# First attention turn behind the last wide tile, and later attention steps shifted, in a hybrid-decoder step on eight cores

## The chip, the cores and the metric

One Trainium2 chip, all 8 of its cores, one launch. The time is the device time in microseconds of the slowest core, as the median of several executions. Every core runs the same program on its own 64 prompt positions (with the positions before them that it needs) and on one of the eight decode requests. No core talks to another; each reads all the weights from HBM itself.

## The reference, cut to what matters

One decoder layer: a projection `z = h @ w_in` whose columns feed three mixers, their joined output times `w_out`, and a gated feed-forward part with a short causal convolution.

```python
h = rmsnorm(x, norm1)
z = h @ w_in
au, av, bq, bk, bv, cq, ck, cv, co, ci, cf = jnp.split(z, IN_OFFSETS, axis=-1)
a_out, a_vrows = chunk_mlp(gelu(au), gelu(av), a_v_gain, a_spatial_w, a_spatial_b)   # A: 4 groups x 128
q = rmsnorm(bq...); k = rmsnorm(bk...)                                               # B: 16 heads of 64
b_out = sink_attn(q, k, v, bias, valid, sink)                                        #    window of 128
ch, C1, n1, m1 = mlstm(cq, ck, cv, ci + bias, cf + bias)                             # C: 4 heads, state 64 x 128
c_out = rmsnorm(ch, c_h_gain) * sigmoid(co)
x = x + concat([a_out, b_out, c_out]) @ w_out
f, new_buf = conv_ffn(rmsnorm(x, norm2), w_up, ffn_conv_w, ffn_conv_b, w_down, conv_buf)
x = x + f
```

Sizes: model width 2048, prompt 512, feed-forward width 5632, all in float32.

## The kernel before, in words

**Weights come in units.** The 178 units of 1 MB (128 partitions x 2048 floats) hold w_in (0 to 29), w_out (30 to 45) and the feed-forward weights (46 to 177). `load` in the sync block (L476) issues them in order, each into one of 14 places in SBUF: `ring` (5), `ring_e` (4), `ring_h` (3), `ring_x` (1), `ring_o` (1). A load waits (L473) on the semaphore `half_used`, which TensorE raises after each half unit, until the place is free. The four `ring_e` places lie over the tokens that only the wide tiles read. They can be filled only when the last wide tile, unit 17 (`("cv", 3)`), is done: this is `EARLY_DONE`. The `ring` place that unit 23 takes is freed at the same moment, so units 23 to 27 are all released by the end of unit 17. The three `ring_h` places, and a `ring` place, are freed by the end of unit 21, the last of the av tiles, which are units 18 to 21 (units 31 to 34).

**Each half unit is split in two.** ScalarE rounds it to a narrower form (`w_hi`, L920), VectorE takes the rest (`low_ring`..., L1225), and TensorE multiplies with both. `w_hi` has 6 places, so ScalarE runs at most 6 halves ahead of TensorE. Tile units (`ck`, `cv`, `bk`, `bv`, `av`) have the weights as the stationary operand (L549 to L559); `ck` and `cv` are wide, since they multiply all 516 rows. The units of `bq`, `cq`, `co`, `au`, w_out and the feed-forward part stream the weights past 70 tokens (L574, L578).

**Small steps between the halves.** The mixers' small operations are cut into steps, and `PE_STEPS`, `ACT_STEPS` and `DVE_STEPS` say behind which (unit, half) each engine does a step. The steps that matter here: `turn0`/`turn1` (16 transposes of the attention probabilities, L764 and L765; ScalarE copies two of the four results, L1075 and L1076, VectorE the other two, L1220), `out0`/`out1` (probabilities times values, L776, copied into `mix` by VectorE), `group1` (turns the second four query tiles, L613, once VectorE's `q_scale1` has made `q_scaled`), `scores1` (the second heads' scores, L745, which wait on `b_read` until VectorE has copied `out0`), `q_sum1`, `q_root1`, `q_scale1` (the norm of those queries: VectorE, ScalarE, VectorE), `read_...` (VectorE takes a tile out of PSUM), `values0`/`values1`, `c_outer`, `s_scores` (other small products). Last, `mix_b`/`mix_c` and `split_b`/`split_c` make the two halves of the mixed rows for w_out; `mix_lo` counts the parts that are split.

The lines that wait, in short:

```python
if load_after[u]:
    sp.wait_ge(s("half_used"), load_after[u])      # L473, ahead of the load of unit u
...
if g < 2:
    pe.wait_ge(s("q_scaled"), g + 1)               # step group0, group1
...
if i:
    pe.wait_ge(s("b_read"), 1)                     # step scores1
...
pe.wait_ge(s("prob"), i + 1)                       # step turn0, turn1
```

Of the kernel before, what the change touches and what calls it, by code (L numbers as in the profile page):

```python
# [118 lines left out]
def hybrid_layer(nc, io):  # L119
# [51 lines left out]
    mix_lo = r_mix.take("mix_lo", [P, KC, NT], F32R)  # L171
# [14 lines left out]
    v_diag = Region(r_z.at, r_z.end - r_z.at).take("v_diag", [P, 4, P])  # L186
# [83 lines left out]
    a_wm = rv.take("a_wm", [P, 4, 2, NT])  # L270
# [36 lines left out]
    def s(name):  # L307

        if name not in sems:
            sems[name] = ctx.enter_context(nc.semaphore(name))  # L310
        return sems[name]
# [95 lines left out]
    def store(eng, dst, src):  # L407
# [8 lines left out]
                (10, 1): ["keys", "group0"], (12, 1): ["cq_turn", "scores0"], (13, 1): ["c_scores"], (15, 1): ["v_own"],  # L416
                (16, 1): ["turn0"], (17, 0): ["out0", "group1"], (17, 1): ["scores1"], (18, 1): ["values0", "c_outer", "s_scores"],
                (20, 1): ["values1"], (21, 1): ["c_sums", "c_state", "c_sample"], (22, 1): ["s_turn"],
                (23, 1): ["c_norm", "turn1"], (25, 1): ["out1", "s_out", "group2"], (27, 1): ["v_turn"], (30, 1): ["group3"],
                (31, 1): ["v_mix"]}  # L420
    ACT_STEPS = {(5, 0): ["norm"], (5, 1): ["gates"], (6, 1): ["k_square"], (8, 0): ["gates_log", "k_root"], (9, 0): ["gates_exp"],
                 (11, 0): ["group0"], (12, 1): ["q_root0"], (13, 0): ["decays", "bias"], (14, 0): ["cq_tok"], (16, 1): ["scores0"],
                 (18, 0): ["v_own"], (19, 0): ["group1", "turn0"], (19, 1): ["q_root1"],
                 (21, 1): ["scores1", "values0", "s_scores"], (23, 1): ["values1"], (24, 1): ["v_gelu", "c_sums", "c_state"],
                 (25, 1): ["c_square"], (26, 1): ["c_root", "turn1"], (28, 0): ["group2"], (28, 1): ["co_sig", "mix_b"],
                 (29, 0): ["mix_c"], (30, 1): ["v_square0"], (31, 0): ["v_square1"], (31, 1): ["group3"], (33, 0): ["u_gelu"],
                 (35, 0): ["mix_a"]}
    DVE_STEPS = {(5, 0): ["norm", "read_ck0", "read_ck1", "read_cv0"], (6, 0): ["read_bk0", "gates"], (7, 1): ["rs_tok"],
                 (8, 0): ["gate_rows", "k_norm"], (11, 0): ["read_cv1", "g_scale", "q_sum0"], (12, 0): ["q_scale0", "rows_out"],
# [4 lines left out]
                 (22, 0): ["read_av2"], (22, 1): ["s_prob", "ones"], (23, 0): ["read_av3"], (24, 1): ["c_sample", "s_turn"],  # L434
                 (26, 1): ["c_norm", "turn1", "a_wm"], (27, 1): ["out1", "s_out"], (28, 1): ["mix_c", "split_b"],
                 (29, 0): ["split_c"], (31, 1): ["v_scale"], (33, 1): ["v_mix"], (34, 0): ["split_a"]}

# [68 lines left out]
    def _(pe):  # L506
# [333 lines left out]
        for i, (g, q) in enumerate(OUT_ORDER):  # L840
# [8 lines left out]
            if i == 3:  # L849
                pe.wait_ge(s("au_gelu"), 1)  # L850
            pe.wait_ge(s("mix_lo"), (3, 1, 1, 2)[q])
            out = ps[0:NT, OUT_BANK[g], :]
# [362 lines left out]
    def _(dve):  # L1215
# [119 lines left out]
        def split_mixed(n, tiles):  # L1335
            dve.wait_ge(s("mix_hi"), n)
            tt(mix_lo[:, tiles, :], mix[:, tiles, :], mix_hi[:, tiles, :].bitcast(F32), SUB).then_inc(s("mix_lo"), 1)

        def step(name):
# [5 lines left out]
            if name == "split_b":  # L1345
                split_mixed(1, slice(4, 12))
            if name == "split_c":
                split_mixed(2, slice(12, 16))
            if name == "split_a":
# [486 lines left out]
```

## Time and profile before

| | us |
|---|---|
| median of the runs (3) | 644.57 |
| lowest, highest | 644.14, 646.26 |
| the profiled execution | 645.34 |
| its span on core 6, the slowest | 643.9 |
| spans of the eight cores | 636.3 (core 0, the fastest) to 643.9 |
| TensorE busy (matmul) | 613.2 (95%) |
| VectorE busy | 561.3 (87%) |
| ScalarE busy | 485.9 (75%) |
| mean DMA rate | 305 GB/s |

The profiled execution's own time is 1.4 us above its slowest span (what lies around the first and last instruction) and 0.8 us above the median. The shares of busy time are averages over stages with different limits: what limits a stage is read from what waits in it.

### The profile page before, as it was taken

The page shows a single profiled execution, that of the slowest core. Times are in us where ns is not written, and L with a number is a line of the kernel's source. Part 1 is how long each engine was busy: PE and PEld are TensorE (multiplying, and loading weights), DVE is VectorE, ACT ScalarE, POOL GpSimd, SP SyncE. Part 2 cuts the span into 40 slices and gives each one's busy share as a digit, 9 for nine tenths or more (in the row PEclk, how much of TensorE's full clock was granted, in tenths as well). Part 3 has the DMA queues.
Part 4 walks back from the last instruction along what each step waited for, and adds up shares of the span by engine and source line. Part 5 has one row for each costly group of instructions (what it writes and reads, how often), then busy time and mean ns, then how long its engine had stood idle before and what let it go on. Part 6 is the DMA issues. An engine that isn't in the chain of part 4 may idle for free.

```text
span 643.9 us, 11033 instructions; the slowest of 8 cores (636.3 to 643.9 us)
## 1 busy us (share of the span) xinstructions
PE 613.2 (95%) x3157; PEld 417.1 (65%) x3157; DVE 561.3 (87%) x820; ACT 485.9 (75%) x697; POOL 23.4 (4%) x52
## 2 busy tenths in 40 slices
PE   2999999999999999889999999999999999999996
PEld 2997989689966666446666666666666666555553
DVE  2888887968898979799999999999999998888896
ACT  4962674647489867798888888888888888777873
POOL 0000000000000000000000000000000000010010
PEclk9999998999999999899999999999999999999998
DMA  8982684739999999999999999999999999999982
GB/s 200 348 288 97 233 262 154 235 135 313 334 344 346 325 340 338 345 364 333 342 346 345 340 330 337 349 345 337 341 333 341 348 340 345 332 345 341 344 296 75
DMA packets 28756, 196.15 MB, mean 305 GB/s; under 512 B 3501, under 2 KB 3765, under 8 KB 5589
## 3 DMA queue, kind: packets, MB, share of 16 engines
q1 hardware_dynamic: 27156, 191.81, 87.5%
q10 hardware_dynamic: 1543, 3.65, 1.8%
q8 instruction: 28, 0.46, 0.3%
q14 instruction: 29, 0.24, 0.2%
HBM read 194.14 MB, written 1.30 MB: 304 GB/s over the span
## 4 chain that ended last, share of the span: by engine, by line
PE 74%; DMA 13%; SPq 4%; DVE 3%; ACT 3%; issue 2%; DVEq 0%; POOL 0%; ACTq 0%; POOLq 0%
PE ps L574 35%; PE ps L578 18%; DMA ring_o<-units 6%; DMA ring_e<-units 5%; PE ps L552 4%; SPq L476 3%; PE ps L549 3%; PE ps L559 2%; PE ps L520 2%; DMA x<-x 2%; PE ps L557 1%; ACT w_hi L920 1%; PE ps L522 1%; PE ps L526 1%; DVE low_ring L1225 1%
## 5 line engine op out<-in xcount | busy, mean ns | idle before, releaser
L1225 DVE TENSOR_TENSOR low_ring<-ring,w_hi 128x1024 fp32r<-128x1024 f32 x148 | 174.5, 1218 | 13.9 <-ACT w_hi L920 13.3
L920 ACT ACTIVATE w_hi<-ring 128x1024 fp32r<-128x1024 f32 x148 | 149.6, 1050 | 37.7 <-PE ps L559 19.3
L574 PE MATMUL ps<-w_hi,h_hi 128*70 128x512 f32 x352 | 139.3, 396 | 2.3 <-ACT w_hi L920 2.3
L574 PE MATMUL ps<-w_hi,h_lo 128*70 128x512 f32 x352 | 138.9, 395 | 0.0
L1225 DVE TENSOR_TENSOR low_ring_e<-ring_e,w_hi 128x1024 fp32r<-128x1024 f32 x90 | 105.8, 1220 | 10.4 <-ACT w_hi L920 10.2
L920 ACT ACTIVATE w_hi<-ring_e 128x1024 fp32r<-128x1024 f32 x90 | 90.6, 1050 | 13.2 <-PE ps L578 5.1
L1225 DVE TENSOR_TENSOR low_ring_h<-ring_h,w_hi 128x1024 fp32r<-128x1024 f32 x66 | 77.6, 1219 | 5.9 <-ACT w_hi L920 5.8
L574 PE MATMUL ps<-w_hi,gate_hi 128*70 128x512 f32 x176 | 70.8, 402 | 4.5 <-DVE gate_lo L1610 2.3
L574 PEld LDWEIGHTS ps<-w_hi,h_hi 128*70 128x70 f32 x352 | 49.3, 140 | 34.7 <-issue 3.3
L574 PEld LDWEIGHTS ps<-w_hi,h_lo 128*70 128x70 f32 x352 | 49.3, 140 | 32.2 <-issue 0.6
L574 PE MATMUL ps<-w_hi,gate_lo 128*70 128x512 f32 x176 | 69.7, 396 | 0.0
L920 ACT ACTIVATE w_hi<-ring_h 128x1024 fp32r<-128x1024 f32 x66 | 65.6, 1047 | 3.9 <-DMA ring_h<-units 3.9
L552 PE MATMUL ps<-h_side,w_hi 128*128 128x396 f32 x160 | 42.5, 350 | 0.0
L1598 DVE SCALAR_TENSOR_TENSOR conv<-zp,param,conv 128x68 f32<-128x68 f32 x176 | 39.0, 283 | 2.3
L578 PE MATMUL ps<-low_ring,h_hi 128*70 128x512 f32 x128 | 40.4, 397 | 0.0
L574 PEld LDWEIGHTS ps<-w_hi,gate_hi 128*70 128x70 f32 x176 | 24.8, 141 | 20.3 <-issue 6.5
L920 ACT ACTIVATE w_hi<-ring_x 128x1024 fp32r<-128x1024 f32 x28 | 28.4, 1050 | 11.2 <-PE ps L559 7.1
L1225 DVE TENSOR_TENSOR low_ring_x<-ring_x,w_hi 128x1024 fp32r<-128x1024 f32 x28 | 33.1, 1218 | 1.8 <-ACT w_hi L920 1.8
L574 PEld LDWEIGHTS ps<-w_hi,gate_lo 128*70 128x70 f32 x176 | 24.9, 142 | 14.3 <-issue 0.6
L1137 ACT ACTIVATE z_tok<-ps,small 70x512 f32<-70x512 f32 x22 | 15.0, 681 | 22.1 <-PE ps L578 22.1
L1156 ACT ACTIVATE conv<-zp,param 128x68 f32<-128x68 f32 x88 | 31.6, 431 | 0.0
L1208 POOL COPY zp<-param 128x8 f32<-128x8 f32 x22 | 14.9, 679 | 455.0 <-ACT zp L1146 455.0
(322 smaller groups left out, 1026.8 us busy)
## 6 DMA issues: line engine op xcount, KB each, us to landing
ring<-units SPq DMA_DIRECT2D x74, 1024.0 KB, 16.9
ring_e<-units SPq DMA_DIRECT2D x45, 1024.0 KB, 18.7
ring_h<-units SPq DMA_DIRECT2D x33, 1024.0 KB, 21.1
ring_x<-units SPq DMA_DIRECT2D x14, 1024.0 KB, 16.6
ring_o<-units SPq DMA_DIRECT2D x10, 1024.0 KB, 22.0
x<-x SPq DMA_DIRECT2D x3, 1032.0 KB, 14.3
param<-param ACTq DMA_DIRECT2D x1, 1187.0 KB, 11.0
x<-x SPq DMA_DIRECT2D x2, 516.0 KB, 8.1
```

Source lines behind the costliest of these rows:

```text
L476: sp.dma_start(raw(u), io["units"][u]).then_inc(unit_in[place_of[u]], 16)
L520: pe.matmul(ps[:, bank(u), 0:S0], w, h_early[:, k, i, :], start=(k == 0 and i == 0), stop=False, skip_group_check=True)
L549: pe.matmul(ps[:, bank(u), 0:S0], w, h_early[:, k, part, :], start=(k == 0 and part == 0), stop=False, skip_group_check=True)
L552: pe.matmul(side_out(u)[:, 0:2 * NS], w, h_side[:, k, :, :], start=(k == 0), stop=False, skip_group_check=True)
L574: pe.matmul(to, tokens(k, part), upper[:, i * cols:(i + 1) * cols], start=(start and part == 0), stop=False, skip_group_check=True)
L578: mm = pe.matmul(to, tokens(k, 0), lower[:, i * cols:(i + 1) * cols], start=False, stop=stop, skip_group_check=True)
L920: nc.scalar.activation(split_at(n, half)[0], raw(n)[:, half * HALF:(half + 1) * HALF], ACT.Copy).then_inc(s("w_hi"), 1)
L1137: nc.scalar.activation(z_tok[:, g % 2, :], ps[0:NT, g % 2, :], ACT.Copy, scale=small[:, 6:7]).then_inc(s("z_tok"), 1)
L1156: nc.scalar.activation(conv[:, g % 2, i, b, :], zp[:, g % 2, i, b, HALO:NT], ACT.Identity, scale=taps[:, GJ * g + b, i, 2:3], bias=taps[:, ...
L1208: nc.gpsimd.tensor_copy(z[:, :, :, QN:QN + 2], conv_state[:, GJ * g:GJ * g + GJ, :, :].rearrange("p b i w -> p i b w"))\
L1225: tt(lower, raw(n)[:, half * HALF:(half + 1) * HALF], upper.bitcast(F32), SUB).then_inc(s("w_lo"), 1)
L1598: o = stt(out=c, in0=zp[:, g % 2, i, b, w:w + ND], scalar=taps[:, GJ * g + b, i, w:w + 1], in1=c, op0=MULT, op1=ADD)
```

## The change

Only the tables of steps change, and with them the numbers that the split of the mixed rows is waited for by. On TensorE `turn0` moves from behind unit 16 to behind unit 17, the last wide tile, and `out0` from the middle of unit 17 to behind unit 18; `values0`, `c_outer` and `s_scores` go from behind 18 to behind 19, `s_turn` and `c_norm` stand together behind 23, `turn1` behind 24, `out1`, `s_out` and `group2` behind 26. ScalarE and VectorE move their parts accordingly. The C part of the mixed rows (tiles 12 to 15) is rounded and split ahead of the B part (tiles 4 to 11).

```diff
-                (16, 1): ["turn0"], (17, 0): ["out0", "group1"], (17, 1): ["scores1"], (18, 1): ["values0", "c_outer", "s_scores"],
-                (20, 1): ["values1"], (21, 1): ["c_sums", "c_state", "c_sample"], (22, 1): ["s_turn"],
-                (23, 1): ["c_norm", "turn1"], (25, 1): ["out1", "s_out", "group2"], (27, 1): ["v_turn"], (30, 1): ["group3"],
+                (17, 0): ["group1"], (17, 1): ["turn0"], (18, 1): ["out0", "scores1"], (19, 1): ["values0", "c_outer", "s_scores"],
+                (20, 1): ["values1"], (21, 1): ["c_sums", "c_state", "c_sample"], (23, 1): ["s_turn", "c_norm"],
+                (24, 1): ["turn1"], (26, 1): ["out1", "s_out", "group2"], (27, 1): ["v_turn"], (30, 1): ["group3"],
...
-            pe.wait_ge(s("mix_lo"), (3, 1, 1, 2)[q])
+            pe.wait_ge(s("mix_lo"), (3, 2, 2, 1)[q])
...
             if name == "split_b":
-                split_mixed(1, slice(4, 12))
+                split_mixed(2, slice(4, 12))
             if name == "split_c":
-                split_mixed(2, slice(12, 16))
+                split_mixed(1, slice(12, 16))
```

**VectorE around unit 17, after the change.** `low_ring` are the low halves of the weights, `q_ms` and `z_bq` the query norm (`q_sum1`, `q_scale1`), `bq` is `group1`, `cv` and `sums` read the last wide tile, `p_t` the turned probabilities.

```order
 L1225 TENSOR_TENSOR low_ring<-ring,w_hi 128x1024 x4
+L1364 TENSOR_REDUCE q_ms<-q_sq 70x8
+L1225 TENSOR_TENSOR low_ring<-ring,w_hi 128x1024 x2
+L1368 RECIPROCAL q_ms<-q_ms 70x8
+L1370 TENSOR_TENSOR z_bq<-z_bq,q_ms 70x512
+L1225 TENSOR_TENSOR low_ring_x<-ring_x,w_hi 128x1024
+L1306 TENSOR_SCALAR bq<-ps,param 128x280
+L1289 TENSOR_TENSOR cv<-ps,rs_55 128x318
+L1220 COPY sums<-ps 128x198
+L1294 TENSOR_TENSOR sums<-sums,ps 128x198
+L1296 TENSOR_TENSOR cv<-sums,rs_55 128x198
 L1220 COPY p_t<-ps 128x132
```

The four copies of `p_t` that began in front of `q_sum1` now come behind the read of `cv`, and the copy of `mix` (`out0`) that stood in front of `bq` is no longer there.

**TensorE in the middle of unit 17, before** (L557 and L559 are the tile's low products, L776 is `out0`, L613 is `group1`, L549 begins the tile's second half):

```order
L557 MATMUL ps<-h_early,low_ring 128x318
L559 MATMUL ps<-h_side,low_ring 128x198
L776 MATMUL ps<-p_t,v_keys 64x264 [waits p_t_act,p_t_dve,v_keys]
L776 MATMUL ps<-p_t,v_keys 64x264 x3
L613 MATMUL ps<-first,z_bq 128x70 [waits q_scaled]
L613 MATMUL ps<-first,z_bq 128x70 x3
L549 MATMUL ps<-h_early,w_hi 128x318 [waits w_hi]
```

After the change `group1` stands there alone; the 16 transposes of `turn0`, which stood in front of the tile, are behind it.

**TensorE behind unit 18, the first av tile, after the change** (L745 is `scores1`):

```order
L559 MATMUL ps<-h_side,low_ring 128x198 [waits w_lo]
L559 MATMUL ps<-h_side,low_ring 128x198 x7
L776 MATMUL ps<-p_t,v_keys 64x264 [waits p_t_act,p_t_dve,v_keys]
L776 MATMUL ps<-p_t,v_keys 64x264 x3
L745 MATMUL ps<-bkv,bq 66x194 [waits b_read,group_read]
L745 MATMUL ps<-bkv,bq 66x194 x7
```

`scores1` has moved from the end of unit 17 to directly behind `out0`, whose copy by VectorE it waits for.

## Rows read from the trace of the kernel before

**Rows 1.** Windows, core 6: us, length, busy by engine, granted clock, DMA share, GB/s.

```profile
136.00:144.00 8.00, 7.21 (x56) 7.00 (x58) 3.29 (x6) 0.85 (x2) 0.72 (x1) 1.00 0.00 0
144.00:146.00 2.00, 2.00 (x16) 1.70 (x13) 1.79 (x4) 0.30 (x1) 1.35 (x1) 1.00 0.11 25
146.00:300.00 154.00, 148.50 (x786) 100.57 (x785) 134.88 (x196) 120.44 (x181) 1.54 (x4) 0.99 1.00 341
300.00:500.00 200.00, 200.00 (x903) 121.81 (x902) 188.88 (x263) 171.08 (x238) 8.93 (x24) 1.00 1.00 340
500.00:620.00 120.00, 115.44 (x513) 68.18 (x512) 105.84 (x148) 97.63 (x135) 9.25 (x14) 1.00 1.00 342
```

**Rows 2.** Who waited for whom, ScalarE, 500 to 640 us: total, times, longest.

```profile
ACT w_hi L920 <- DMA ring<-units: 6.2, 8, 1.1
```

**Rows 3.** The chain of waits, two successive half units of the feed-forward part.

```profile
289.00 0.93 PE ps L574 x4
...
290.38 0.93 PE ps L574 x4
```

**Rows 4.** Timeline, the loads' queue: start us, length, line, what.

```profile
143.64 3.35 SPq L476 DMA_DIRECT2D ring_e<-units  x4
...
167.08 0.33 SPq L476 DMA_DIRECT2D ring<-units  x1
```

**Rows 5.** Line L476, the one load issued at 161.6 us (unit 30).

```profile
DMA to landing us min/median/max: 12.8/12.8/12.8
```

**Rows 6.** Timeline, TensorE, around unit 17 and at the end of unit 21.

```profile
127.81 0.22 PE L764 MATMUL ps<-first,sx 66*128 66x66 f32 x1
...
128.74 0.54 PE L549 MATMUL ps<-h_early,w_hi 128*128 128x318 f32 x2
...
134.72 1.11 PE L776 MATMUL ps<-p_t,v_keys 128*64 128x264 f32 x8
136.79 0.44 PE L613 MATMUL ps<-first,z_bq 70*128 70x70 f32 x4 [0.96 <-DVE z_bq L1370]
...
143.08 1.53 PE L745 MATMUL ps<-bkv,bq 64*66 64x194 f32 x16
...
166.83 3.70 PE L697 MATMUL ps<-decay,v_tok 128*128 128x70 f32 x32
```

**Rows 7.** Timeline, VectorE, in the same stretch.

```profile
131.99 0.89 DVE L1220 COPY p_t<-ps 128x132 f32<-128x132 f32 x4
132.80 0.68 DVE L1364 TENSOR_REDUCE q_ms<-q_sq 70x8 f32<-70x512 f32 x1
...
135.96 0.69 DVE L1370 TENSOR_TENSOR z_bq<-z_bq,q_ms 70x512 f32<-70x512 f32 x1
...
137.70 0.42 DVE L1220 COPY mix<-ps 128x264 f32<-128x264 f32 x1
```

**Rows 8.** Timeline, ScalarE, in the same stretch.

```profile
131.08 0.26 ACT L1075 ACTIVATE p_t<-ps 128x132 f32<-128x132 f32 x1
...
131.72 1.07 ACT L920 ACTIVATE w_hi<-ring 128x1024 fp32r<-128x1024 f32 x1
133.55 1.28 ACT L1054 ACT_TABLE_LOAD   x1 [0.76 <-DVE q_ms L1364]
```

**Rows 9.** Timeline, VectorE, the read of the first av tile, first and last piece.

```profile
151.58 0.35 DVE L1220 COPY sums<-ps 128x198 f32<-128x198 f32 x1
...
152.50 0.37 DVE L1300 TENSOR_TENSOR av<-sums,rs 128x198 f32<-128x198 f32 x1
```

**Rows 10.** Windows, core 0, then core 6 (three): columns as in the first group.

```profile
92.00:102.00 10.00, 10.00 (x75) 9.39 (x74) 7.07 (x18) 4.12 (x5) 0.00 (x0) 1.00 0.28 81
...
92.00:102.00 10.00, 10.00 (x58) 9.38 (x57) 7.92 (x16) 3.42 (x4) 0.00 (x0) 0.83 0.37 123
...
256.00:266.00 10.00, 7.73 (x27) 4.18 (x26) 7.59 (x11) 5.51 (x8) 0.00 (x0) 0.83 1.00 351
274.00:284.00 10.00, 7.08 (x34) 3.99 (x33) 9.74 (x14) 9.12 (x13) 0.00 (x0) 1.00 0.99 342
```

More of the change, by code:

```diff
@@ L422, in hybrid_layer @@
                  (11, 0): ["group0"], (12, 1): ["q_root0"], (13, 0): ["decays", "bias"], (14, 0): ["cq_tok"], (16, 1): ["scores0"],
[L423 to L426, printed above, removed]
+                 (18, 0): ["v_own"], (19, 0): ["group1"], (19, 1): ["q_root1"], (20, 0): ["turn0"],
+                 (22, 0): ["scores1", "values0", "s_scores"], (23, 1): ["values1"], (24, 1): ["v_gelu", "c_sums", "c_state"],
+                 (25, 1): ["c_square"], (26, 1): ["c_root"], (27, 0): ["turn1"], (28, 0): ["group2"], (29, 0): ["co_sig", "mix_c"],
+                 (29, 1): ["mix_b"], (30, 1): ["v_square0"], (31, 0): ["v_square1"], (31, 1): ["group3"], (33, 0): ["u_gelu"],
                  (35, 0): ["mix_a"]}
@@ L430, in hybrid_layer @@
                  (12, 1): ["decay"], (13, 0): ["read_cv2", "group0", "keys"], (14, 1): ["read_bv0", "cq_read", "scores0"],
[3 rows of a table removed]
-                 (22, 0): ["read_av2"], (22, 1): ["s_prob", "ones"], (23, 0): ["read_av3"], (24, 1): ["c_sample", "s_turn"],
-                 (26, 1): ["c_norm", "turn1", "a_wm"], (27, 1): ["out1", "s_out"], (28, 1): ["mix_c", "split_b"],
-                 (29, 0): ["split_c"], (31, 1): ["v_scale"], (33, 1): ["v_mix"], (34, 0): ["split_a"]}
[3 rows of a table added]
+                 (22, 0): ["prob1"], (22, 1): ["read_av2", "s_prob", "ones"], (23, 0): ["read_av3"], (24, 1): ["c_sample"], (25, 1): ["s_turn"],
+                 (26, 1): ["c_norm"], (27, 0): ["turn1"], (27, 1): ["a_wm"], (28, 0): ["out1", "s_out"], (29, 0): ["mix_c", "split_c"],
+                 (29, 1): ["split_b"], (31, 1): ["v_scale"], (33, 1): ["v_mix"], (34, 0): ["split_a"]}
     AFTER = 12
```

6 rows, old and new, of the table DVE_STEPS are left out of this document.

## The prediction

> **What bounds the kernel now.** I began with the windows on the slowest core, core 6, since the busy shares of the page mix stages. From 146 us on the DMA engines are busy all the time and move 340 to 342 GB/s in each of the three long stretches [rows 1]; in the 8 us before 144 they move nothing, though all the weights of w_out and the feed-forward part are still to come. At 341 GB/s a unit of 1.049 MB takes 3.08 us. Then I read how fast TensorE uses units: a half of the feed-forward part begins 1.38 us after the half before it [rows 3], so a unit takes it 2.8 us with nothing in its way. TensorE is thus the faster one, by 0.3 us a unit, and lives on the places that were filled while it worked on small steps. Up to 500 us that stock holds: TensorE is busy for 200.00 of 200 us [rows 1]. Behind it the stock is gone: TensorE is busy for 115.44 of 120 us, and ScalarE, which rounds each half before TensorE may use it, waits for landing weights, 6.2 us for `ring` alone [rows 2]. Everything behind 500 us runs at the pace of the loads. The chain of waits gives 74% to TensorE, which is true step by step in the middle, but a delay there is paid from stock.
>
> So the end is fixed by when the unbroken stream of loads starts, plus its volume. The stream starts at the end of unit 17, the last wide tile: TensorE leaves it at 143.08 [rows 6], and at 143.64 the four `ring_e` loads go out at once [rows 4]; their first bytes flow about 2 us later (25 GB/s from 144 to 146, [rows 1]). A microsecond taken off TensorE's way to the end of unit 17 is a microsecond off the end. One taken off or added behind it counts only if it breaks the stream, or eats TensorE's stock.
>
> **Ahead of the end of unit 17.** The change takes two steps out of TensorE's way. `turn0` is 16 transposes from 127.81 to 128.74, 0.93 us; `out0` begins at 134.72 and takes 1.11 us [rows 6]. Together 2.04 us. But `group1`, in the middle of the same tile, stays there, and it already waited 0.96 us for VectorE's `q_scale1` [rows 6]. What comes behind it starts when `q_scaled` does, however early TensorE arrives. So the gain is what VectorE gains.
>
> VectorE has no idle time in front of it: behind the low halves come the copies of `turn0` from 131.99 and `q_sum1` from 132.80 [rows 7]. The copies go; 132.80 minus 131.99 is 0.81 us, and `q_sum1` starts that much earlier, since its input from ScalarE is ready before ScalarE's own copies begin at 131.08 [rows 8]. Behind `q_sum1` stands ScalarE's `q_root1`, which already waited 0.76 us for it [rows 8]; ScalarE loses its four copies (131.08 to 131.72, 0.64 us) as well and has its next rounding done at 132.1, before the sum. So the whole chain moves by 0.81 us: `q_scale1` starts at 135.15 instead of 135.96 [rows 7], `group1` at 135.98 instead of 136.79, and unit 17 ends at 142.27 instead of 143.08. TensorE now reaches `group1` at 133.79 (134.72 minus 0.93), so its stop grows from 0.96 to 2.2 us: 1.23 of the 2.04 us taken away come back as waiting. Term: **-0.81 us**. Bounds: -2.04 if the wait did not grow, 0 if something else held `q_scale1`; I take -0.81, because every predecessor of `q_scale1` is in the rows.
>
> **Behind unit 17.** TensorE has more to do before unit 21 ends: `turn0` and `out0`, 2.04 us. And `scores1` now stands directly behind `out0` and waits for its copy into `mix`, which VectorE does behind the read of the first av tile. That read starts as the tile ends and takes 152.87 minus 151.58, 1.3 us [rows 9], longer than the 1.11 us of `out0`; then comes the copy, 0.42 us [rows 7]. So `scores1` waits 1.3 + 0.4 - 1.1, with the handing over some 0.75 us, and the work queued behind it on TensorE with it. Nothing on VectorE waits for TensorE there that was not waiting before, except that `turn0`'s copies now stand behind the read of `cv`, 2 us ahead of their use. The end of unit 21, 166.83 before [rows 6], comes at 166.83 - 0.81 + 2.04 + 0.75 = 168.8.
>
> That is 2.0 us later, and it releases units 31 to 34 (31 was issued at 167.08 [rows 4]), so the loads' queue is the place to look. Unit 30, issued at 161.6 at unit 20's end, landed 12.8 us later [rows 5], at 174.4. With the stream 0.8 us earlier it would land at 173.5, and at the earliest at some 172.3. Unit 31 is issued at 169.1 and needs about 2 us to its first bytes (143.64 and the row of 144 to 146, above): 171.1. The stream stays whole by about 1 us. Term: 0, between 0 and +2.8 us (2.0 later plus 0.8 earlier, with no stock at all); I take 0, as 5 us of unit 30 are still to come when unit 31 goes out.
>
> The rest is moved, not added. `values0`, `c_outer` and `s_scores`, `s_turn`, `c_norm`, `turn1`, `out1`, `s_out` and `group2` come one unit later with their readers; what they feed stands several units behind. The order of the mixed rows: w_out's first unit now needs only the C part. It costs 0: TensorE waits there for one part where it waited for both, and the stock of loads covers it. TensorE reaches w_out 1 to 1.5 us later than before. If the stock were not there, that would be the price of the whole second half; it costs nothing, since TensorE falls short of work only at 500 us and then by 4.6 us up to 620 [rows 1].
>
> **Sum.** -0.81 + 0 + 0 = -0.8 us. Against the profiled execution: 645.34 to 644.5. That execution lay 0.8 us above the median of the runs, so against the median of 644.57 it makes **643.8 us**. A measurement of this kernel can tell about 0.3%, 1.9 us, from no change, so I forecast no change that can be told, with a small gain inside it.
>
> **Rivals.**
>
> *The clock falls at the longer stop.* The stop of 0.96 us left the granted clock alone. Stops of more than 2 us do not always: around 259 us, where TensorE is busy for 7.73 of 10 us, the clock of the window is 0.83, and around 278 us, with 7.08 of 10, it is 1.00 [rows 10]. A window of 10 us at 0.83 has lost 1.7 us. It has shown already what that costs: core 6 had 0.83 in 92 to 102 us and core 0 had 1.00 [rows 10], and core 6 is the slowest, core 0 the fastest. If the stop of 2.2 us does it on the slowest core, unit 17 ends at 144.0: -0.81 + 1.7 = +0.9, **645.5 us**, slower than before. It decides from the point where the lost clock is worth more than the 0.81. For it: the length, like that at 259. Against: it must hit a core that is behind, and the tile's dense products stand on both sides. Chance 0.14. The Trainium skill (TensorE: Matmul & The Clock Gate, the section on the HAM clock gate) has the half clock as the default, from which sustained activity releases the array; by that rule a longer stop speaks against this change, and the trace agrees at 259 us and not at 278.
>
> *The stream breaks in front of units 31 to 34.* Released 2.0 us later while the stream runs 0.8 us earlier, they could leave the DMA engines idle: up to 2.8 us, so between 643.8 and 646.6, with **645.2 us** in the middle. For it: a margin of only 1 us, worked out for one core. Against: no window of core 6 behind 146 is short of bytes. Chance 0.10.
>
> *TensorE decides after all.* Then its 1.2 us later arrival counts: **645.8 us**. The 115.44 of 120 us speak against it. Chance 0.03. By the Trainium skill (DMA: Bandwidth & Descriptors, its specifications) a core's share of the HBM is about 358 GB/s; a unit would take 2.93 us, near TensorE's 2.8, and the sum would lean to this case. The trace has 341.
>
> *`group1` is not held.* If `q_scale1` came in time, both steps would count in full: 644.57 - 2.04 = **642.5 us**, and with the stop of 0.96 gone as well 641.6. The busy VectorE speaks against it. Chance 0.11.
>
> **How the numbers follow.** My forecast, -0.3 to -1.5 us, has 0.62. Faster by over 0.3% (below 642.6) takes the last rival and the tail of the forecast: 0.16. Slower by over 0.3% (above 646.5) takes the upper end of the broken stream, the clock falling and the stream breaking together, and a spread of runs such as 644.14 to 646.26: 0.08. The rest, 0.76, is no change. The range leaves out 641.6 and the worst of the breaks: 642.2 to 645.9.
>
> **What would show it.** Right: on TensorE the stop before `group1` is 2.0 to 2.3 us, unit 17 ends 0.8 us earlier against the tile's start, a new stop of 0.5 to 1 us stands before `scores1`, unit 21 ends some 2 us later, the windows behind 146 us keep 340 GB/s, and ScalarE again waits for landing units from some 500 us on. Wrong: the clock below 1.00 in 134 to 140 us; a dip of the DMA rate at 168 to 174; an end that moves by more than the first load behind unit 17 does.

## The result, and the profile after

The changed kernel took **648.37 us** (median of 6 executions: five from 646.9 to 649.58, and one of 713.56 in which cores 4 to 7 were granted a clock of only 0.81 to 0.85), the kernel before 645.35 us in the same series (644.14 to 646.26, 6 executions). The ratio without that one execution is 1.0046, its 95% interval 1.0029 to 1.0063: slower by 0.46%, some 3.0 us. The forecast was 643.8, its range ended at 645.9, and slower by over 0.3% had a chance of 0.08. In most of the experiments' executions, of the kernel before as well, six or all eight cores ran at a granted clock of 0.86 to 0.95, and the medians are 665 to 692 us; an effect of 0.3% can't be read there from the slowest core, so such medians are given but not argued from.

The profiled execution took 646.9 us, its span was 645.5. All its cores lie between 642.0 and 645.5, where they had lain between 636.3 and 643.9; the mean of the eight spans went from 640.3 to 644.5. So in these two executions the slowest core shows less of the change than the others do.

**The places the prediction spoke of** came out as it said, on TensorE of core 6, the core of the rows of before. These are timeline rows (start, length, engine, line, what; in brackets the idle time in front and who ended it):

```profile
131.88 0.33 PE L557 MATMUL ps<-h_early,low_ring 128*128 128x318 f32 x1
...
135.28 0.44 PE L613 MATMUL ps<-first,z_bq 70*128 70x70 f32 x4 [2.21 <-DVE z_bq L1370]
...
147.23 1.11 PE L776 MATMUL ps<-p_t,v_keys 128*64 128x264 f32 x8
149.30 1.53 PE L745 MATMUL ps<-bkv,bq 64*66 64x194 f32 x16 [0.96 <-DVE mix L1220]
...
168.19 3.03 PE L697 MATMUL ps<-decay,v_tok 128*128 128x70 f32 x26
```

`group1` now waits 2.21 us instead of 0.96 [rows 6], a new stop of 0.96 us stands before `scores1`, and unit 21 ends at 168.2 instead of 166.8. This core reached the end of unit 16 0.7 us earlier than in the trace of before, so that is 2.1 us more work and waiting behind it.

**A place it did not speak of** is the end of unit 30, the first of w_out, where `group3` turns the normed values. In the kernel before, `group3` followed the unit's last product without a gap; in the changed one TensorE first stops for 1.69 us. First the kernel before, then the changed one, both core 6:

```profile
204.48 0.62 PE L578 MATMUL ps<-low_ring_x,mix_hi 128*70 128x512 f32 x2
204.95 0.41 PE L613 MATMUL ps<-first,z_tok 70*128 70x70 f32 x4
205.16 0.42 PE L574 MATMUL ps<-w_hi,mix_hi 128*70 128x512 f32 x1
```

```profile
205.57 0.64 PE L578 MATMUL ps<-low_ring_x,mix_hi 128*70 128x512 f32 x2
207.89 0.44 PE L613 MATMUL ps<-first,z_tok 70*128 70x70 f32 x4 [1.69 <-ACT z_tok L981]
208.38 0.43 PE L574 MATMUL ps<-w_hi,mix_hi 128*70 128x512 f32 x1
...
209.90 0.63 PE L574 MATMUL ps<-w_hi,mix_hi 128*70 128x512 f32 x1
210.33 0.63 PE L574 MATMUL ps<-w_hi,mix_lo 128*70 128x512 f32 x1
```

The last two rows show what the stop brings with it. The products of the next half unit take 0.63 us each, where in the kernel before they take 0.39, and each starts 0.43 us after the one before it instead of 0.23: the clock has gone from its upper level (2.4 GHz) to the lower one (1.2 GHz). The stop is there on all eight cores, the fall on six of them.

The stop is ScalarE's doing, and one has to go back 14 us to see it. ScalarE, kernel before, then the changed one, core 6:

```profile
190.46 1.28 ACT L1094 ACT_TABLE_LOAD   x1 [0.62 <-PE ps L613]
191.76 0.41 ACT L1094 ACTIVATE co<-ps 128x280 f32<-128x280 f32 x1
192.06 0.66 ACT L1107 ACTIVATE mix_hi<-mix 128x560 fp32r<-128x560 f32 x1
...
194.59 0.44 ACT L1107 ACTIVATE mix_hi<-mix 128x280 fp32r<-128x280 f32 x1 [0.92 <-DVE mix L1344]
```

```profile
194.25 1.28 ACT L1094 ACT_TABLE_LOAD   x1 [2.05 <-PE ps L613]
195.55 0.41 ACT L1094 ACTIVATE co<-ps 128x280 f32<-128x280 f32 x1
197.23 0.44 ACT L1107 ACTIVATE mix_hi<-mix 128x280 fp32r<-128x280 f32 x1 [1.27 <-DVE mix L1344]
...
207.07 0.67 ACT L981 ACTIVATE z_tok<-ps,rs_tok 70x512 f32<-70x512 f32 x1
```

`group2` comes one unit later, so ScalarE idles 2.05 us for it instead of 0.62. Then it stands before the C part, which VectorE has yet to multiply, and idles 1.27 us more, while the B part (128x560) lies ready behind it in the order. From there to `z_tok` it has no pause longer than 0.2 us in which to make that up.

**The stream of loads** kept running but thinned out. Windows of core 6 (us, length, busy by engine, clock, DMA share, GB/s; the same stretches as [rows 1]):

```profile
146.00:300.00 154.00, 145.88 (x771) 97.80 (x770) 130.74 (x193) 116.20 (x178) 1.37 (x4) 0.98 0.96 328
300.00:500.00 200.00, 200.00 (x902) 121.87 (x901) 188.33 (x262) 170.85 (x239) 8.90 (x24) 1.00 1.00 338
500.00:620.00 120.00, 116.91 (x524) 70.44 (x523) 107.81 (x146) 97.99 (x135) 8.43 (x14) 1.00 1.00 340
```

In the first stretch it is 328 GB/s instead of 341. Part of the difference lies where the prediction looked for a break, between 168 and 174 us; core 6, the kernel before and then the changed one:

```profile
168.00:174.00 6.00, 6.00 (x59) 5.35 (x60) 5.60 (x9) 3.21 (x5) 0.00 (x0) 1.00 0.95 322
```

```profile
168.00:174.00 6.00, 6.00 (x48) 5.35 (x48) 5.58 (x11) 3.27 (x4) 0.00 (x0) 1.00 0.75 239
```

The DMA engines are busy for a share of 0.75 there instead of 0.95. On cores 0, 3 and 4 the share is 0.77 to 0.80 as well, on the other four 0.91 to 0.96, where the kernel before has 0.95 to 1.02 on all eight. The rest is lost later. The time from issue to landing of the loads issued between 270 and 330 us shows how thin the stream is there; the first fence is the kernel before, the second the changed one:

```profile
DMA to landing us min/median/max: 9.9/12.8/15.0
```

```profile
DMA to landing us min/median/max: 6.4/8.8/11.4
```

A load that lands sooner after its issue, at no higher rate, had less in flight ahead of it. So loads were held back before their issue, and what they wait for there is a place that TensorE frees (L473).

When the loads fell behind can be counted from the bytes that the DMA engines had moved by a given time, with the times shifted so that unit 16 ends at 125.5 us on every core (MB against the kernel before):

| by (us) | 200 | 260 | 290 | 330 | 400 | 600 |
|---|---|---|---|---|---|---|
| changed kernel, 8 cores | -0.7 | -1.2 | -1.6 | -1.9 | -1.8 | -2.1 |

At 341 GB/s, 2.1 MB are 6.1 us of the stream. Nearly all of it is lost before 330 us; from there to the end the two streams run side by side.

**The chain of waits** is weaker evidence than it looks. This is where it leaves TensorE for the loads' queue, kernel before and changed kernel, core 6 (start, length, what):

```profile
498.51 0.94 PE ps L574 x4
499.45 0.48 PE ps L578 x2
499.99 3.94 SPq L476
...
517.15 34.64 DMA ring_e<-units
```

```profile
543.27 0.92 PE ps L574 x4
544.19 0.48 PE ps L578 x2
544.73 3.14 SPq L476
```

On core 6 the chain followed TensorE up to 500 us in the kernel before, step after step, and up to 545 us after the change; behind that stand loads in flight (34.64 us for one, and a second of 36.45 in the kernel before). But this shift is core 6's alone: the other seven cores leave TensorE between 537 and 568 us before, and all eight between 527 and 565 us after. And the stream's lag does not grow behind 330 us, so the point where the chain leaves TensorE is not the point up to which TensorE's lateness reaches the loads.

### The profile page after: what moved, and what is told of

It is laid out like the page before. It is cut to its first block, busy times and chain, and to the rows that moved or that the text cites. A ratio compares the mean times of both kernels' runs of the same rounds, so it can differ in the third digit from the quotient of the medians.

```text
span 645.5 us, 11033 instructions; the slowest of 8 cores (642.0 to 645.5 us)
## 1 busy us (share of the span) xinstructions
PE 612.7 (95%) x3157; PEld 416.9 (65%) x3157; DVE 562.2 (87%) x820; ACT 485.5 (75%) x697; POOL 21.7 (3%) x52
## 4 chain that ended last, share of the span: by engine, by line
PE 75%; SPq 7%; DMA 7%; ACT 4%; DVE 4%; issue 3%; DVEq 0%; ACTq 0%; POOL 0%; POOLq 0%
PE ps L574 36%; PE ps L578 18%; SPq L476 7%; DMA ring_o<-units 5%; PE ps L552 4%; PE ps L549 3%; PE ps L559 2%; ACT w_hi L920 2%; PE ps L520 2%; DMA x<-x 1%; PE ps L557 1%; DVE low_ring L1225 1%; PE ps L522 1%; PE ps L526 1%; PE ps L883 1%
## 5 line engine op out<-in xcount | busy, mean ns | idle before, releaser
L578 PE MATMUL ps<-low_ring_e,h_hi 128*70 128x512 f32 x96 | 30.0, 394 | 1.2 <-DVE low_ring_e L1225 1.2
L549 PE MATMUL ps<-h_early,w_hi 128*128 128x318 f32 x128 | 30.6, 321 | 0.0
```

The costliest lines, as they stand in the source:

```text
L549: pe.matmul(ps[:, bank(u), 0:S0], w, h_early[:, k, part, :], start=(k == 0 and part == 0), stop=False, skip_group_check=True)
L578: mm = pe.matmul(to, tokens(k, 0), lower[:, i * cols:(i + 1) * cols], start=False, stop=stop, skip_group_check=True)
```

## Where the 3 us are

I took the start of the last product of a unit as its mark on each of the eight cores of the two profiled executions, and averaged (us between marks):

| TensorE's time, mean of 8 cores | before | changed | difference |
|---|---|---|---|
| end of unit 16 to end of unit 34 | 91.1 | 96.7 | +5.6 |
| unit 34 to unit 60 | 81.3 | 81.4 | +0.1 |
| unit 60 to unit 140 (some 300 to 520 us) | 225.3 | 225.3 | 0.0 |
| unit 140 to unit 177 | 112.3 | 111.1 | -1.2 |

The sum is +4.5. TensorE was 0.4 us earlier at the end of unit 16, where nothing is changed, so it ends 4.1 us later, and the spans are 4.2 us longer in the mean. Of 5.6 us lost around the change, 1.2 came back, all of it behind unit 140.

Two theories had to be told apart. **Theory P** (places): the places come free as TensorE works, so TensorE's lateness passes to the loads and to the end, but for some 1.3 us (the 1.2 us above) by which it waits less for landing weights near the end. **Theory S** (stream) is the prediction's: the end is the start of the stream behind unit 17 plus its volume, lateness behind it is free, and the loss is something else.

## The experiments

**A dose of lateness alone.** The kernel before, with matmuls that no one reads behind the seventh unit of w_out (unit 36), six or three of them; nothing else moves.

```diff
             for name in PE_STEPS.get((U_OUT + i, 1), ()):
                 step(name)
+            if i == 6:
+                for _ in range(6):
+                    pe.matmul(ps[:, 7, :], ident, first[:, 0:512], start=True, stop=True)
```

> The kernel before with 6 extra float32 matmuls of 128x512 behind unit 36 (their product is not used): TensorE about 5.2 us late from there, clock and stream start untouched. Theory P: 5.2 less 1.3, +3.9 us at the end. Theory S: 0 us.

> The same with 3 extra matmuls: TensorE about 2.6 us late. Theory P: +1.3 us, so that the two doses differ by their own difference of 2.6 us. Theory S: 0 us.

Measured: 652.72 us (650.79 to 656.0, 4 executions) with six, 648.42 (647.49 to 657.0, 4) with three. The kernel before read 676.46 in the same series, at a lower clock, and 645.35 in the series of the result; neither can be set against them, since here cores 4 to 7 had clocks down to 0.95. The executions in which cores 0 and 1 both kept a clock of 0.98 or more allow a cleaner reading, by the mean of their two spans: 640.0 for the kernel before (3 executions), 641.3 with three (4), 643.6 with six (4), each with a standard error of about 0.5. On those two cores, in the profiled executions, the unit with the insertion took 2.6 and 5.1 us longer.

```profile
222.96 5.31 PE L859 MATMUL ps<-first 128*128 128x512 f32 x12
```

So 2.6 us of lateness cost 1.3 us and 5.1 us cost 3.6: the second dose of 2.5 us passed almost whole (2.3), the first was half absorbed. In the next series on the same chip the kernel before read 640.9 (5 executions); against that the costs are 0.4 and 2.7. The first dose alone is thus within the noise, the large one is not, and theory S had it at 0. Cores 0 and 1 also ran at 0.97 to 0.99 in the kernel before and at 0.99 to 1.00 here, which can only have hidden some of the cost. No step of the change is in these kernels, no new stop, no earlier stream.

The bytes tell the same, counted as above on cores 0 to 3, which kept 0.99 here (MB against the kernel before):

| by (us) | 200 | 260 | 290 | 330 | 400 | 600 |
|---|---|---|---|---|---|---|
| three matmuls | -0.1 | -0.1 | -0.7 | -1.0 | -0.9 | -1.0 |
| six matmuls | 0.0 | -0.7 | -1.3 | -1.7 | -1.7 | -1.7 |

At 341 GB/s the lags at 600 us are 3 and 5 us, the size of TensorE's lateness, and all of it had come about by 330 us. That is theory P, and theory S as written falls: lateness behind unit 17 is not free. Both doses stand at some 223 us. Whether lateness that arises behind 330 us costs anything was not tested; the even lag there leaves room for the prediction's stock.

**The first part alone**: the rows of the three tables up to unit 22 from the changed kernel, the rest from before.

```diff
-                (16, 1): ["turn0"], (17, 0): ["out0", "group1"], (17, 1): ["scores1"], (18, 1): ["values0", "c_outer", "s_scores"],
+                (17, 0): ["group1"], (17, 1): ["turn0"], (18, 1): ["out0", "scores1"], (19, 1): ["values0", "c_outer", "s_scores"],
```

> Only the part of the change up to unit 21 (turn0 and out0 behind units 17 and 18, values0, c_outer and s_scores behind 19); the later steps and the mixed rows as before. Theory P (places): all 14 places are full by about 290 us, so a load cannot go out before TensorE has left an earlier unit, and TensorE's lateness behind unit 17 passes to the end, less about 1.3 us. TensorE should be some 2 us late from unit 22 on, no stop at 206 us: +0.5 to +1.5 us. Theory S (stream, the forecast): only the end of unit 17 counts: -0.8 to 0 us. Profile: a stop of 2.2 us before group1, of 0.96 us before scores1, none before group3.

> The first part alone, once more on an undisturbed chip. Theory P (TensorE's lateness behind unit 17 passes to the end, less about 1.3 us): TensorE 2 us late at unit 22, end +0.5 to +1.5 us. Theory S (the start of the stream decides): -0.8 to 0 us.

> The first part of the change alone (turn0 behind unit 17, out0 and scores1 behind unit 18, values0 behind unit 19), the later steps as before. Both theories: TensorE stops 2.2 us ahead of group1 and 0.96 us ahead of scores1, no stop ahead of group3, TensorE about 2 us late from unit 21 on. Theory P (the places of the ring are full from about 260 us on, so what TensorE is late beyond a slack of about 1.3 us comes out at the end): +0.5 to +1.2 us against the kernel before, and up to 1.7 us more on cores whose clock falls behind the 2.2 us stop. Theory S of the prediction (TensorE's lateness behind unit 17 is free, the loads start 0.2 to 0.8 us earlier): -0.8 to -0.2 us.

> The first part of the change alone. Theory P: TensorE about 2 us late from unit 21 on, 1.3 us of it free: +0.3 to +1.2 us against the kernel before. Theory S: -0.8 to -0.2 us.

**The later part alone**: `s_turn`, `turn1`, `out1`, `s_out` and `group2` with their readers, and C ahead of B.

```diff
-                (23, 1): ["c_norm", "turn1"], (25, 1): ["out1", "s_out", "group2"], (27, 1): ["v_turn"], (30, 1): ["group3"],
+                (24, 1): ["turn1"], (26, 1): ["out1", "s_out", "group2"], (27, 1): ["v_turn"], (30, 1): ["group3"],
```

> Only the later part (s_turn, c_norm, turn1, out1, s_out, group2 one unit later, C part of the mixed rows first), the steps up to unit 21 as before. Theory P: ScalarE waits for group2 and then for the C part, is late for group3, TensorE stops 1.7 us at unit 30 and the granted clock falls behind it: TensorE about 3 us late from unit 31 on, end +1.5 to +2.5 us. Theory S: TensorE's lateness is absorbed and unit 17 ends as before: 0 us.

> The later part alone, once more on an undisturbed chip. Theory P: a stop of 1.7 us at unit 30 with a fall of the clock behind it, TensorE some 3 us late, end +1.5 to +2.5 us. Theory S: 0 us. If both parts together explain the change, this one and the first part alone add up to its +3 us.

> The later part alone (s_turn, turn1, out1, s_out, group2 one unit later, C rounded ahead of B), the first part as before. TensorE stops 1.70 us ahead of group3 and its clock falls behind it on most cores (another 1.7 us): 3.4 us late from unit 31 on, on top of nothing. Theory P: +2.0 to +2.5 us against the kernel before. Theory S: 0 to +0.3 us.

The first part ran in four series, the later one in three, without a change between them. The medians against the kernel before of the same series were 678.62 to 676.46, 675.74 to 671.91, 677.13 to 677.34 and 679.14 to 677.45 for the first part; 675.37 to 676.46, 676.87 to 671.91 and 675.23 to 677.34 for the later one. The ratios with an interval are 1.0029 (0.9996 to 1.0061) and 0.9968 (0.9921 to 1.0015): inconclusive. The traces say more, since up to 200 us most cores had their full clock. The later part alone brings the stop before `group3`, and with it sometimes the lower clock: on 1, 3 and 1 of the eight cores in its three profiled executions, where the changed kernel had 6. Why it was so much rarer stays open. TensorE's timeline, core 0 and then core 1 of one execution:

```profile
205.96 0.44 PE L613 MATMUL ps<-first,z_tok 70*128 70x70 f32 x4 [1.69 <-ACT z_tok L981]
...
207.32 0.44 PE L613 MATMUL ps<-first,z_tok 70*128 70x70 f32 x4 [1.70 <-ACT z_tok L981]
```

and the windows around these stops, in the same order:

```profile
204.00:214.00 10.00, 8.26 (x52) 6.03 (x51) 8.34 (x15) 9.66 (x13) 0.00 (x0) 1.00 1.02 358
...
205.00:215.00 10.00, 8.30 (x45) 5.87 (x44) 7.37 (x10) 9.53 (x13) 0.00 (x0) 0.83 0.99 347
```

Equal stops, 1.69 and 1.70 us; core 0 kept its clock and core 1 lost it. The first part alone has no stop there.

**`group2` back where it was**, all else as changed:

```diff
-                (24, 1): ["turn1"], (26, 1): ["out1", "s_out", "group2"], (27, 1): ["v_turn"], (30, 1): ["group3"],
+                (24, 1): ["turn1"], (25, 1): ["group2"], (26, 1): ["out1", "s_out"], (27, 1): ["v_turn"], (30, 1): ["group3"],
```

> The changed kernel with one name moved back: group2 on TensorE behind unit 25 instead of 26. Theory P, with late group2 as the cause of the stop at unit 30: ScalarE no longer waits for it, the stop of 1.7 us and the clock's fall behind it go, TensorE 3.4 us earlier than in the changed kernel, end +0 to +1 us against the kernel before. Rival: the stop stays, because it is the C part of the mixed rows that ScalarE waits for; then +3 us as in the changed kernel.

I had put the stop down to the late `group2`. This took that away and the stop before `group3` grew, to 2.02 us on core 0, with one more of 0.92 us before `group2`:

TensorE, core 0:

```profile
191.09 0.44 PE L613 MATMUL ps<-first,z_tok 70*128 70x70 f32 x4 [0.92 <-ACT z_tok L981]
```

ScalarE no longer waits for `group2`. It then waits 3.46 us in one piece for VectorE's product, for the C part is first in its order and VectorE is late with it:

```profile
199.26 0.44 ACT L1107 ACTIVATE mix_hi<-mix 128x280 fp32r<-128x280 f32 x1 [3.46 <-DVE mix L1344]
```

The time was 679.21 us, 671.91 for the kernel before. That pointed at the order of the two parts.

**The order back**: B ahead of C again, in the half units that the changed kernel uses.

```diff
-                 (25, 1): ["c_square"], (26, 1): ["c_root"], (27, 0): ["turn1"], (28, 0): ["group2"], (29, 0): ["co_sig", "mix_c"],
-                 (29, 1): ["mix_b"], (30, 1): ["v_square0"], (31, 0): ["v_square1"], (31, 1): ["group3"], (33, 0): ["u_gelu"],
+                 (25, 1): ["c_square"], (26, 1): ["c_root"], (27, 0): ["turn1"], (28, 0): ["group2"], (29, 0): ["co_sig", "mix_b"],
+                 (29, 1): ["mix_c"], (30, 1): ["v_square0"], (31, 0): ["v_square1"], (31, 1): ["group3"], (33, 0): ["u_gelu"],
```

VectorE's table and the numbers that are waited for follow suit. It ran in four series.

> The changed kernel with the B part rounded ahead of the C part again, in the same half units as it now has C ahead of B; all else as changed. If the swapped order makes part of the stop ahead of group3 (ScalarE idles 1.28 us for VectorE's product of the C part, while the B part lay ready), the stop of 1.70 us shrinks by 1.0 to 1.3 us, the clock falls there on fewer cores or none, and the time is 1.0 to 2.7 us under the changed kernel's 648.4. If the stop comes from group2 being one unit later alone (the 2.05 us that ScalarE idles for it), it stays at 1.6 to 1.7 us and so does the time, within 0.5 us.

> The changed kernel with the B part rounded ahead of the C part again, in the half units of the change. The stop of 1.70 us ahead of group3 is gone and with it the fall of the granted clock there: TensorE is about 3.2 us less late from unit 31 on than in the changed kernel (1.9 us late against before instead of 5.2). Theory P (all but some 1.3 us of TensorE's lateness comes out at the end): 1.5 to 3 us under the changed kernel's 648.4, so 0 to +1.5 us against before. Theory S (the lateness is free, the loss lies elsewhere): the changed kernel's time within 0.7 us.

> The changed kernel with the B part rounded ahead of the C part again. TensorE takes 93.5 us from the end of unit 16 to the end of unit 34 (91.1 before, 95.0 to 98.0 changed). Theory P: 1.5 to 3 us under the changed kernel, 0 to +1.5 us against before. Theory S: the changed kernel's time within 0.7 us, so +2.3 to +3.7 us against before.

> The changed kernel with the B part rounded ahead of the C part again. TensorE takes 93.5 us from the end of unit 16 to the end of unit 34 (91.1 before, 95.0 to 98.0 changed). Theory P: 0 to +1.5 us against before. Theory S: +2.3 to +3.7 us against before, as the changed kernel.

ScalarE rounds the B part in the time in which it had waited, then the C part without waiting (core 0):

```profile
193.44 1.28 ACT L1094 ACT_TABLE_LOAD   x1 [2.06 <-PE ps L613]
194.73 0.41 ACT L1094 ACTIVATE co<-ps 128x280 f32<-128x280 f32 x1
195.03 0.66 ACT L1107 ACTIVATE mix_hi<-mix 128x560 fp32r<-128x560 f32 x1
195.60 1.05 ACT L920 ACTIVATE w_hi<-ring 128x1024 fp32r<-128x1024 f32 x1
196.54 0.42 ACT L1107 ACTIVATE mix_hi<-mix 128x280 fp32r<-128x280 f32 x1
```

and TensorE hardly stops:

```profile
205.70 0.44 PE L613 MATMUL ps<-first,z_tok 70*128 70x70 f32 x4 [0.31 <-ACT z_tok L981]
```

Wait and clock were the swap's, though `group2` still comes late. The wait of 2.06 us for it is in both kernels; without the swap only 0.31 us of stop reaches TensorE. In time the four series gave 678.86 to 677.34, 678.45 to 677.45 (ratio 1.0022, 0.9978 to 1.0066), 692.74 to 691.01 and 670.87 to 667.24: 1.0 to 3.6 us above the kernel before each time. That does not tell P's 0 to +1.5 from S's +2.3 to +3.7.

**The stops filled**: the changed kernel with matmuls that no one reads in front of `group1` and `group3`.

```diff
+                if g == 1:
+                    for _ in range(2):
+                        pe.matmul(ps[:, 7, 0:440], ident, first[:, 0:440], start=True, stop=True)
+                if g == 3:
+                    pe.wait_ge(s("b_read"), 3)
+                    for _ in range(2):
+                        pe.matmul(ps[:, 5, 0:360], ident, first[:, 0:360], start=True, stop=True)
```

> The changed kernel with matmuls that no one reads in its two longest stops: two of 128x440 ahead of group1, two of 128x360 ahead of group3 (about 2 us and 1.6 us of TensorE's time). TensorE is as late as in the changed kernel but never still there. If the falls of the granted clock behind the stops carry part of the loss, the fall at about 207 us is gone on all cores, TensorE is 1.5 to 1.7 us less late behind unit 31, and the time 1 to 1.7 us under the changed kernel's. If the stops alone carry it, the time is the changed kernel's within 0.5 us.

TensorE's timeline, core 0:

```profile
134.06 0.44 PE L620 MATMUL ps<-first,z_bq 70*128 70x70 f32 x4 [0.67 <-DVE z_bq L1377]
...
206.69 0.44 PE L620 MATMUL ps<-first,z_tok 70*128 70x70 f32 x4 [0.49 <-ACT z_tok L988]
```

TensorE is held up as long as in the changed kernel, but busy for most of it, and core 0, like core 1, keeps its full clock at both places. Core 0 over 204 to 214 us, the changed kernel, then this one:

```profile
204.00:214.00 10.00, 8.25 (x40) 5.34 (x38) 7.20 (x10) 9.89 (x13) 0.00 (x0) 0.83 1.00 351
```

```profile
204.00:214.00 10.00, 9.51 (x56) 6.79 (x55) 7.72 (x12) 9.91 (x13) 0.00 (x0) 1.00 1.00 342
```

What the clock did on the other cores is less clean. None has the products of 0.63 us of the lower level at either place, but cores 2 to 7 were granted 0.82 to 0.93 from 204 to 216 us, the level in between of the last section, and cores 6 and 7 0.93 to 0.94 at `group1` too. So on the cores that can be read the clock did not fall where TensorE was kept busy through the wait, which fits the stillness as the cause. The time, 678.1 against 677.34, tells nothing (ratio 1.0014, 0.9963 to 1.0065).

**A first part without its stops**: `group1` behind unit 17, `scores1` in the middle of unit 19, the later steps as before.

```diff
-                (17, 0): ["group1"], (17, 1): ["turn0"], (18, 1): ["out0", "scores1"], (19, 1): ["values0", "c_outer", "s_scores"],
+                (17, 1): ["group1", "turn0"], (18, 1): ["out0"], (19, 0): ["scores1"], (19, 1): ["values0", "c_outer", "s_scores"],
```

> The first part, but with group1 moved out of unit 17 too (behind it, ahead of turn0) and scores1 in the middle of unit 19, so that no stop is left ahead of the end of unit 17 or ahead of scores1. The stream starts 3.2 us earlier (2.04 for turn0 and out0, 0.96 for the stop, 0.25 for group1), while TensorE is only 1 us earlier at unit 22. Theory S: -3.2 us at the end. Theory P: about -1 us, TensorE's own gain.

> The first part alone with group1 behind unit 17 and scores1 in the middle of unit 19: neither stop (2.2 us, 0.96 us) is there, nor the stop of 0.96 us of the kernel before. Theory P: TensorE is 0.5 to 1.5 us earlier than in the kernel before at the end of unit 21, the first wide unit's place comes free about 1 us earlier: -1.5 to 0 us against the kernel before, and 1 to 2.5 us under the first part alone. Theory S: -1.5 to -0.5 us against before (the loads start earlier by group1's time and the stop), 0.5 to 1.0 us under the first part alone.

> The first part alone with group1 behind unit 17 and scores1 in the middle of unit 19: TensorE takes 90.65 us for units 16 to 34, 0.45 us less than before, and ends unit 17 3.5 us earlier. Theory P (the end follows TensorE's lateness): -0.5 to 0 us against before, which can't be told from no change. Theory S (the end follows the start of the loads behind unit 17): -3.5 to -1.5 us.

TensorE, core 0:

```profile
136.78 0.41 PE L613 MATMUL ps<-first,z_bq 70*128 70x70 f32 x4
...
142.79 1.11 PE L776 MATMUL ps<-p_t,v_keys 128*64 128x264 f32 x8
...
146.36 1.53 PE L745 MATMUL ps<-bkv,bq 64*66 64x194 f32 x16
```

No stop before `group1` or `scores1` is left, and unit 17, with no small step in it, takes 11.8 us instead of 15.3. The loads of units 23 to 27 thus go out 3.5 us earlier, which by theory S should all come off the end. TensorE's time from unit 16 to 34 is only 0.45 us shorter, since the work comes behind the tile instead. Measured: 667.31 us, 667.24 for the kernel before; in two earlier series 672.46 to 671.91, and 686.84 to 677.45, where cores 6 and 7 were granted only 0.89 in the profiled execution; why, stays open. By these medians theory S's -3.5 to -1.5 is not there, but most cores ran at a reduced clock in all three series. By cores 0 and 1 of the one series where they kept 0.98, the kernel is 1.6 us faster (639.3 to 640.9, standard errors 0.7 and 0.5): more than its 0.45 us of TensorE's time, near the lower end of S. So the times do not decide here. The bytes do: on these two cores the loads are ahead by 1.3 MB at 144 us, by 0.1 MB at 200 and by nothing at 330 us. The lead was lost waiting for places.

**All variants side by side.** TensorE's time from the end of unit 16 to the end of unit 34, on cores that kept their clock there:

| kernel | us |
|---|---|
| before | 91.1 |
| first part without its stops | 90.65 |
| later part alone | 92.9 |
| first part alone | 93.2 |
| order back (both parts, B ahead of C) | 93.5 |
| changed, stops filled | 94.9 |
| changed, no fall of the clock (core 4) | 94.95 |
| changed, one fall / both falls | 96.4 to 96.6 / 98.0 |

The differences add up: the first part costs 2.1, the later steps 0.3 on top of it, the swapped order 1.45, which makes 94.95, and each fall of the clock 1.5 to 1.7. The mean over the changed kernel's cores, 96.7, is 1.8 above the cores without a fall. On one chip where cores 0 and 1 kept a clock of 0.98 or more, the mean of their spans came in nearly the same order: kernel before 640.9 (5 executions), first part without its stops 639.3 (5), first part 641.0 (3), later part 641.6 (6), `group2` back, with 97.8 us in this stretch, 644.6 (3), with standard errors of 0.4 to 0.7. Lateness of 2 us hardly shows in them, lateness of 6.7 us costs 3.7.

## Why the prediction was wrong, point by point

- **The bound** is the step that failed: "TensorE is thus the faster one ... and lives on the places that were filled while it worked on small steps", and "So the end is fixed by when the unbroken stream of loads starts". TensorE's stock was read as loads that come whatever TensorE does, and the stream as unbroken from unit 17 on. Up to some 330 us neither holds: the loads go out one by one as TensorE frees places, so 2.6 and 5.1 us of extra work at 223 us set the loads back by 1.0 and 1.7 MB (3 and 5 us), and the large one cost 2.7 to 3.6 us at the end; the changed kernel's loads are 1.9 MB behind by 330 us. Behind 330 us the picture of a full stream and a shrinking stock is not contradicted. DMA engines and TensorE both busy without a gap (200.00 of 200 us) do not tell which of them decides, and the windows of 340 GB/s were too long to show a stream that thins out for some tens of us.
- **"TensorE reaches w_out 1 to 1.5 us later than before ... it costs nothing"**: it was 1.8 us later where the clock stayed (from the end of unit 16 to the start of unit 30 74.6 us before, 76.4 on cores 2 and 4 to 7 after), and it does cost, beyond the 1.2 us that came back behind unit 140. With it falls the term 0 for what lies behind unit 17. Worked out by P from the prediction's own numbers, the first part was -0.81 + 2.04 + 0.75 = +2.0 us on TensorE's way, and measured it is +2.1.
- **Ahead of the end of unit 17**: the -0.81 us is right where the clock stayed: from the end of unit 16 to the end of unit 17 it is 14.5 us instead of 15.3, and the stop grew to the 2.2 us forecast. At the end it counts only as one term of that +2.1.
- **"The rest is moved, not added"** missed 1.45 us of stop and the falls behind it. I looked at TensorE's wait for the mixed rows and not at ScalarE, the engine that the swap made wait. By my own rule, who waits for whom when a wait is added, `z_tok` behind it should have been followed to `group3`.
- **The clock falls at the longer stop** was a rival, at 1.7 us and 0.14. It did, on cores 0, 1 and 3, and cost some 1.5 us each. The rule from the Trainium skill (TensorE: Matmul & The Clock Gate, the part on the HAM clock gate) that activity releases the clock spoke against the change as it was cited, and the trace agrees on these three cores: their clock went to the lower level behind the stop and came back under dense work. That the slowest core must be hit mattered less than I thought, because the second stop, which I had not seen, took the clock on six of eight.
- **The stream breaks** was a rival at 0.10, and it happened in part: between 168 and 174 us the DMA share was 0.75 to 0.80 on four cores, and on average the loads were 0.7 MB (2 us) behind by 200 us. The margin of "about 1 us" was not there. But this is a third of the lag; the rest came between 200 and 330 us.
- **TensorE decides after all** had 645.8 us and a chance of 0.03. It comes nearest to what was measured, as TensorE's lateness did reach the end, by way of the places. Its price took only the 1.2 us of lateness that I knew of.

What stays open: how the 3.0 us of the median split between the first and the later part at the end. The traces give each part's time on TensorE; a time at the full clock on all cores was not had for the parts. Also open is why a lag of 6.1 us in the loads became 4.2 us in the spans.

## What to carry to other kernels

A ring of buffers ties loads and compute both ways. Before calling one of them the bound, ask what lets the next transfer out: where that is the compute engine freeing a place, its lateness can pass through, however full the DMA engines look in a long window. The bytes moved by a given time, before and after, show where the loads fall behind; the point where the chain of waits changes over does not. When two jobs on one engine change places, check at the time of the first whether its input is ready; the job that was ready and stood first was cover for a wait. And an idle TensorE may cost more than its idle time: here a stop of about 2 us was followed in many cases by a further 1.5 us at the lower clock. Moving it or keeping the engine busy through it avoided that on the cores that can be read; a gain in time from the filling was not shown.

## What the hardware showed that I had not expected

- The granted clock fell behind stops of 1.7 to 2.2 us with dense work on both sides, and not always: on 3 of 8 cores behind the 2.2 us stop and on 6 of 8 behind the 1.7 us one in the changed kernel, and in the kernel with the later part alone on only 1 to 3 of 8, two cores of one execution with equal stops among them. The stops of 0.96 us in the same traces did it on no core.
- With all eight cores busy there is a level between the two. A core in the filled kernel, core 6 from 226 to 246 us:

```profile
226.00:246.00 20.00, 20.00 (x78) 12.16 (x77) 16.50 (x15) 13.32 (x14) 0.00 (x0) 0.81 0.99 345
```

TensorE is busy all the time and granted 0.81. The Trainium skill (TensorE: Matmul & The Clock Gate, the part on the HAM clock gate) tells of a limiter of 13/16 once three cores of a die do dense products. 13/16 is 0.81, and this window agrees; the two profiled executions of the kernel before and of the change do not, with 0.98 to 1.00 from 146 us on, with all eight cores busy in the same way.
